# A hybrid decoder trunk on eight cores: order of the start-up squares, place of four row loads, order of the last norms

## The edit

Tile 0's squares come ahead of softplus on ScalarE, and their sum ahead of the constants on VectorE. The loads of tile 1's rows, and what stands behind them on SyncE's queue, wait for the weights `d_xa[1]` (step 2's) instead of `d_xb[0]` (step 0's). Tile 1's squares move from steps 1 and 2 to the ends of steps 2 and 3, and its norm from steps 4 to 6 to steps 5 and 6. In the second phase the norm of the last unit but one comes behind the additions of the last unit, and the last unit's norm and store are cut in two halves of 512 columns.

```diff
-SQUARES = {1: [4, 5], 2: [6, 7]}
+SQUARES = {2: [4, 5], 3: [6, 7]}
...
-RSTD = {3: 1}
+RSTD = {4: 1}
...
-SPREAD1 = 4
+SPREAD1 = 5
...
-NORMS = {4: [(1, 0), (1, 1)], 5: [(1, i) for i in (2, 3, 4)], 6: [(1, i) for i in (5, 6, 7)]}
+NORMS = {5: [(1, i) for i in range(4)], 6: [(1, i) for i in range(4, 8)]}
...
 # SyncE
                 for i in range(8):
                     load_xT(0, i)
-                e.wait_ge(d_xb[0], 16)
+                e.wait_ge(d_xa[1], 16)
                 for i in range(4, 8):
                     load_xin(i)
...
-                        e.dma_start(out=y_d[seq, r0:r0 + U, :], in_=xr[a][:]).then_inc(d_y[a], 16)
+                        if t - 2 < NU - 1:
+                            e.dma_start(out=y_d[seq, r0:r0 + U, :], in_=xr[a][:]).then_inc(d_y[a], 16)
+                        else:
+                            e.dma_start(out=y_d[seq, r0:r0 + U, 0:512], in_=xr[a][:, 0:512]).then_inc(d_y[a], 16)
+                            e.wait_ge(v_y, t)
+                            e.dma_start(out=y_d[seq, r0:r0 + U, 512:D], in_=xr[a][:, 512:D]).then_inc(d_y[a], 16)
...
 # ScalarE
                 e.dma_start(out=cst[:, 0:NCST], in_=cst_d).then_inc(d_cst, 16)
+                (the 8 squares of xT0 here)
                 e.wait_ge(d_cst, 16)
                 (softplus: Exp, Ln)
-                (the 8 squares of xT0 here)
...
                     for i in SQUARES.get(q, ()):
-                        square(i)
+                        if i >= 8:
+                            square(i)
...
                         e.activation(out=xcb[q % 2][:], in_=bx[q % 4], func=AF.Copy).then_inc(a_xcb, 1)
+                    for i in SQUARES.get(q, ()):
+                        if i < 8:
+                            square(i)
...
 # VectorE: the 7 additions of tile 0's squares move ahead of the wait for d_cst; and
+                def final(i, hs):
+                    e.wait_ge(p_r3, 2 * i + 2)
+                    e.scalar_tensor_tensor(out=xr[i % 5][:, hs], in0=xr[i % 5][:, hs], scalar=stat2[:, 3, i:i + 1], in1=fg[:, hs],
+                                           op0=ALU.mult, op1=ALU.mult).then_inc(v_y, 1)
...
-                        e.wait_ge(p_r3, 2 * i + 2)
-                        e.scalar_tensor_tensor(out=xr[i % 5][:], in0=xr[i % 5][:], scalar=stat2[:, 3, i:i + 1], in1=fg[:],
-                                               op0=ALU.mult, op1=ALU.mult).then_inc(v_y, 1)
+                        if i < NU - 2:
+                            final(i, slice(0, D))
+                        if i == NU - 1:
+                            final(i - 1, slice(0, D))
+                            final(i, slice(0, 512))
+                            final(i, slice(512, D))
```

More of the change, by code:

```diff
@@ L436, in _ @@
                         e.wait_ge(v_y, t - 1)
-                        e.dma_start(out=y_d[seq, r0:r0 + U, :], in_=xr[a][:]).then_inc(d_y[a], 16)
+                        if t - 2 < NU - 1:
[4 more added lines that the diff above has]
+                            e.dma_start(out=y_d[seq, r0:r0 + U, 512:D], in_=xr[a][:, 512:D]).then_inc(d_y[a], 16)
                 for a in range(5):
-                    e.wait_ge(d_y[a], 16 * len(range(a, NU, 5)))
+                    e.wait_ge(d_y[a], 16 * (len(range(a, NU, 5)) + (a == (NU - 1) % 5)))
             @block.gpsimd
@@ L733, in _ @@
                 e.dma_start(out=cst[:, 0:NCST], in_=cst_d).then_inc(d_cst, 16)
[L734 to L737, removed]
                 for i in range(8):
@@ L743, in _ @@
                     e.activation(out=sq0[i % 2] if i else rbc[:], in_=xT0[i], func=AF.Square, scale=D ** -0.5).then_inc(a_s0, 1)
+                e.wait_ge(d_cst, 16)
+                e.activation(out=cst[:, TMP:TMP + 8], in_=cst[:, LAM:LAM + 8], func=AF.Exp, scale=-1.0).then_inc(a_sp, 1)
+                e.wait_ge(a_sp, 1)
+                e.activation(out=cst[:, TMP:TMP + 8], in_=cst[:, TMP:TMP + 8], func=AF.Ln, bias=1.0).then_inc(a_sp, 1)
                 bank = filled1(e, "rb", 0)
@@ L890, in _ @@
                 e.tensor_copy(out=ident[:], in_=identf[:]).then_inc(v_id, 1)
+                for i in range(1, 8):
+                    e.wait_ge(a_s0, i + 1)
+                    if i >= 2:
+                        e.wait_ge(v_s0, i - 1)
+                    e.tensor_tensor(out=rbc[:], in0=rbc[:], in1=sq0[i % 2], op=ALU.add).then_inc(v_s0, 1)
                 e.wait_ge(d_cst, 16)
@@ L898, in _ @@
                                 op0=ALU.mult).then_inc(v_ch, 1)
[L899 to L903, removed]
                 for i in range(8):
```

## The computation

```
h = rmsnorm(x, norm_g)                       # x: 16 x 2048 x 1024
z = h @ w_in -> xa, ga, xb, gb, ma, mb       # 40 blocks of 128 columns
ya = rg_lru(causal_conv4(xa), w_a, w_x, softplus(-lam)) * silu(ga)
yb = scale * (group_linear(multi_window_mean(xb) - xb)) * silu(gb)
m  = sigmoid(ma) * (ya @ P_lru) + sigmoid(mb) * (yb @ P_pool)
x  = x + m @ w_out
x  = x + sigmoid(rmsnorm(x, ple_norm_g) @ w_pg) * (p @ w_pe)
y  = rmsnorm(x, final_g)
```

## Baseline

| | |
|---|---|
| time, median of 3 | 1106.01 us (1103.99 to 1106.67) |
| profiled execution: its time, its span on the slowest core | 1103.9 us, 1102.3 us |
| PE busy | 1036.1 us, 94% |
| DVE busy | 873.7 us, 79% |
| ACT busy | 713.7 us, 65% |
| POOL busy | 368.1 us, 33% |

### One profiled run, no edit

One profiled execution on the slowest core, in us unless ns is written; L12 is line 12 of the kernel. 1 busy time (PEld: TensorE's weight loads), 2 busy tenths in 40 slices (PEclk: granted clock), 3 DMA queues, 4 the chain that ended last, 5 costly groups with the idle time before them and its releaser, 6 DMA issues.

```text
span 1102.3 us, 19171 instructions; the slowest of 8 cores (1096.5 to 1102.3 us)
## 1 busy us (share of the span) xinstructions
PE 1036.1 (94%) x4906; PEld 470.1 (43%) x4906; DVE 873.7 (79%) x1171; ACT 713.7 (65%) x1127; POOL 368.1 (33%) x618
## 2 busy tenths in 40 slices
PE   2776899999999999999999999999999999999994
PEld 0322344444444444444444444444444444444441
DVE  4599999799888979988987998788336777777775
ACT  3878877778677777776777677775114555555553
POOL 6446434234223423322342332241002333333331
PEclk9999999999999999999999999999999999999997
DMA  8999554375557321332331211111755555555542
GB/s 152 222 188 180 135 143 123 99 93 159 128 86 164 105 88 58 115 115 68 97 115 49 77 54 44 39 59 58 221 168 158 176 171 159 173 178 159 173 133 79
DMA packets 72922, 136.69 MB, mean 124 GB/s; under 512 B 7136, under 2 KB 35936, under 8 KB 72672
## 3 DMA queue, kind: packets, MB, share of 16 engines
q1 hardware_dynamic: 60848, 114.33, 33.7%
q0 software_dynamic: 11824, 21.11, 13.8%
q10 hardware_dynamic: 144, 0.04, 0.0%
HBM read 128.23 MB, written 33.04 MB: 146 GB/s over the span
## 4 chain that ended last, share of the span: by engine, by line
PE 79%; DVE 7%; issue 5%; DMA 5%; ACT 2%; POOL 1%; DVEq 0%; SPq 0%; ACTq 0%; POOLq 0%
PE ps L600 53%; PE qs L691 10%; PE qs L707 10%; DMA xT<-xT 2%; DVE bx L914 2%; PE qs L714 2%; DMA w_f_sb<-w_in 2%; PE ps L637 2%; PE tp L678 1%; DVE bx L956 1%; DVE thg L968 1%; DVE mT L946 0%; DVE hT L875 0%; DVE bx L1005 0%; PE ps L657 0%
## 5 line engine op out<-in xcount | busy, mean ns | idle before, releaser
L600 PE MATMUL ps<-hT,w_f_sb 128*128 128x512 bf16 x1536 | 361.7, 385 | 15.9 <-DMA w_f_sb<-w_in 5.9
L600 PEld LDWEIGHTS ps<-hT,w_f_sb 128*128 128x128 bf16 x1536 | 150.9, 99 | 207.4 <-issue 35.0
L914 DVE SCALAR_TENSOR_TENSOR bx<-xs,cst,bx 128x512 f32<-128x512 f32 x192 | 185.8, 968 | 58.6 <-ACT bx L772 44.6
L600 PE MATMUL ps<-hT,w_m_sb 128*128 128x512 bf16 x1024 | 231.5, 379 | 0.0
L600 PEld LDWEIGHTS ps<-hT,w_m_sb 128*128 128x128 bf16 x1024 | 100.0, 98 | 121.0 <-issue 0.9
L552 POOL TENSOR_SCALAR be<-be 128x512 f32<-128x512 f32 x64 | 64.5, 1008 | 205.4 <-ACT be L796 196.4
L707 PE MATMUL qs<-w_pg_sb,x1nT 128*128 128x512 bf16 x512 | 122.5, 383 | 0.0
L600 PE MATMUL ps<-ya,w_p 128*128 128x512 bf16 x512 | 120.9, 379 | 0.0
L691 PE MATMUL qs<-w_out_sb,mI 128*128 128x512 bf16 x512 | 115.6, 379 | 0.1
L768 ACT ACTIVATE xs<-ps 128x512 f32<-128x512 f32 x64 | 38.1, 596 | 106.0 <-PE ps L600 106.0
L963 DVE TENSOR_TENSOR_SCAN be<-ba,carry,bx 128x512 f32<-128x512 f32 x64 | 84.5, 1320 | 14.7 <-DVE bx L956 14.2
(11 more groups left out here) (108 smaller groups left out, 1639.6 us busy)
## 6 DMA issues: line engine op xcount, KB each, us to landing
w_p<-scr_wp SPq DMA_DIRECT2D x56, 384.0 KB, 3.4
xr<-x SPq DMA_DIRECT2D x32, 512.0 KB, 4.0
y<-xr SPq DMA_DIRECT2D x32, 512.0 KB, 2.6
xT<-xT SPq DMA_DIRECT2D x56, 256.0 KB, 6.0
xin<-x SPq DMA_DIRECT2D x24, 512.0 KB, 4.4
m_scr<-mT SPq DMA_DIRECT2D x64, 128.0 KB, 1.7
mI<-m_scr SPq DMA_DIRECT2D x16, 512.0 KB, 5.2
w_f_sb<-w_in POOLq DMA_DIRECT2D x12, 512.0 KB, 36.8
```

The source lines that it names most:

```text
L600: ins = e.matmul(bank[:], lhsT=w[:, k, :], rhs=src[:, k, :], start=(k == 0), stop=(k == nk - 1))
L914: e.scalar_tensor_tensor(out=bx[q % 4], in0=xs[:, tap:tap + T], scalar=col(CW + tap * 8 + s), in1=bx[q % 4], op0=ALU.mult, op1=ALU.add).th ...
```

## A guess before measuring

The change acts at the two ends, where TensorE is not full; the long middle only shifts with the start. 1106.0 - 2.2 (end) - 2.3 (start) = 1101.5 us, between 1097 and 1106.5.

## Measured

New time over old: 1.0035, so close to no change.

The changed kernel takes 1109.84 us in the median against 1105.95 us before; the ratio is 1.0035, with a 95% interval of 1.0026 to 1.0044. The medians hold a few disturbed executions, in which the cores of one die ran longer at a lower granted clock; every ratio here is taken over undisturbed ones alone, run beside the kernel before on the same chip. The profiled execution took 1110.2 us with a span of 1108.6 us on its slowest core, core 1, which was also the slowest core of the profile before.

A forecast was written before the change was run, and what follows sets the result against it.

The forecast's parts named there:

- The end: 2.2 us, "nearly sure": Kernel's end: moving the last-but-one unit's norm saves about 1.7 us, halving the last norm and store perhaps 0.5 us.
- The wait for step 2's weights goes: Start: with the rows behind them, step 2's weights land some 4 us sooner, ending TensorE's 3.68 us wait.
- I expect 2.3 us of the 3.7 to survive.: Start: 2.3 us of the weight-wait gain remains after tile 1's moved squares on nearly full ScalarE and possibly late rows.
- the sum: Whole kernel: 1106.0 less 2.2 us at the end and 2.3 us at the start gives 1101.5 us.
- The way to slower: Start: SyncE's queue ten us later stalls ScalarE about 4 us at rows and step 5's row tile; near 1110 us; slower 0.12.
- Tile 0's squares ahead of softplus gain nothing certain: Start: ScalarE's table load at 7.40 us waits for x's first block instead of constants, landing at about the same time.

The follow-up runs named there:

- both delays removed by order alone: Changed kernel, rows left late: step 5's row tile loaded ahead of x blocks 4 to 7, spread behind step 5's products for r and i; ratio 0.9990.

## Review

### Why the prediction was wrong

The main cause of the slower time is the start, which lost about 6.5 us while the end gave 2.7 us back. Two delays make that loss, and either alone is enough for most of it: the spread of tile 1's norm, at the head of step 5 before its input was ready, held up step 5, and the row loads, released ten us later, held up steps 5 to 8. The changed kernel took 1.0035 times the time before. With the row loads put back alone it still took 1.0026; with the spread moved behind step 5's other products alone, 1.0025; with both, 0.9977, the same as the end of the change alone on the kernel before, 0.9976. That two-by-two comparison is what shows the cause. It also clears a third suspect: with both undone, tile 1's squares and norms still stand in their later steps, and no loss clear of the noise is left.

*The end: 2.2 us, "nearly sure".* Right in size and in most of its mechanism. The forecast was 1.7 us from the norm of the last unit but one, moved behind the last unit's additions, and 0.5 us from halving the last norm and store. The change's end alone on the kernel before measured a ratio of 0.9976, 2.7 us. The trace shows where 1.8 us of it come from: the last square follows the one before it by 4.76 us instead of 6.53 us, since the 1.28 us norm no longer stands ahead of the additions. The halves are not seen: from the last square to the end that kernel takes 8.0 us and the kernel before 7.9 us. The store of half the bytes, issued at 1099.44 us, ended 4.16 us later at 1103.6 us; the whole one had taken 4.24 us from its issue at 1098.06 us.

*The wait for step 2's weights goes, once the rows are released behind them.* Right. TensorE's 3.68 us wait vanished and step 2's first product was copied by ScalarE 3.1 us sooner (37.1 instead of 40.3 us, mean of the cores).

*"I expect 2.3 us of the 3.7 to survive."* This is the step that failed: for tile 1's squares and the late rows the prediction took 1.4 us off the gain, and the start lost 6.5 us instead. At step 3 only 0.4 us were left (49.2 instead of 49.5 us), because at the end of step 2 ScalarE waited 2.4 us for the late rows. It took two squares of 1.04 us there, as in the kernel before; the two at the end of step 3, where the kernel before has none, put step 4 behind by 1.1 us (57.9 instead of 56.8 us, means of the cores). The gain was spent. And the account stopped there, at the engine that does the squares. It did not follow what comes of them.

*What the sum put at nothing: the chain behind the squares.* The last square ended at 57.9 us instead of 46.4 us. Behind it GpSimd computes the statistics and four diagonals, TensorE spreads these with small products, and in the program these products stand at the head of step 5, ahead of the step's own. In the kernel before they stood at the head of step 4, and TensorE already waited 1.45 us for the diagonals there: there was no slack. The change moves them by one step, some 9.5 us (56.8 to 66.3 us in the kernel before), but the diagonals were ready 13.4 us later (64.62 instead of 51.27 us). TensorE stood 4.09 us for them, and step 5 reached ScalarE 3.7 us late (70.0 instead of 66.3 us), in good part because TensorE's clock was lower behind that wait (the last section has the numbers). The prediction gave the later norm no price. It is a wait in the in-order program of an engine that has other work behind it. Moving the spread behind the step's products for r and i, with the row loads put back, removed this delay at once (step 5 at 66.4 us).

*The way to slower: all of SyncE's queue ten us later, two stalls of ScalarE of 4 us, near 1110 us.* The sum put these stalls at nothing. As a rival the mechanism was right, and the chance of a slower kernel, 0.12, was much too low. The row tile of step 5, the first rows of the next tile for ScalarE to square, took 33.5 us to land where it had taken 32.2 us, from an issue 10.4 us later (45.63 instead of 35.27 us). Both facts could be had from the rows before: the queue works in order and the loads behind the rows keep their durations, so that tile had to land near 78 us (35.27 plus some ten plus 32.2), and ScalarE had squared it at 72.28 us before. The stalls came to 12.2 us over four steps, against 1.4 us before, for in the program each tile's load begins only when the tile before it has been squared. The measured 1109.84 us agrees with the 1110 us only by luck, since this delay undone alone gave back 1 us: the other stood behind it.

The Trainium skill, DMA: Bandwidth & Descriptors, section Queues, rings and completion order, says that each DMA engine takes turns, packet by packet, between the queues that have work. By that, holding one queue back speeds the other only for as long as it is held. The traces agree: the blocks of `w_f_sb` issued in the first 60 us, step 2's among them, landed in a median of 27.6 us instead of 36.8 us, the later ones of `w_m_sb` in 75.6 us instead of 77.1 us, and the rows took 13.2 us instead of 12.9 us once released.

*Tile 0's squares ahead of softplus gain nothing certain.* Right. The table load began at 7.23 us, on the first block of x, instead of 7.40 us, and the first square at 8.52 instead of 9.12 us, and whatever that gave, step 3 was no more than the 0.4 us named above sooner.

What stays open is whether late rows could pay with every load in its best place. With both delays removed by order alone and the rows left late, the kernel took 0.9990 of the time before, 1.5 us more than with the end of the change alone; ScalarE then stood 5.30 us for the second row tile instead of the first. The intervals (0.9977 to 1.0003 and 0.9965 to 0.9986) overlap a little: no gain of the late rows is seen, and that they cost 1.5 us is not beyond doubt.

### What to carry to other kernels

When work is moved to a later step, follow its result through every engine to the in-order program in which someone waits for it, and read how soon it was ready before: slack at the producer says nothing about the consumer. When a load is released later, add the delay to the landing of everything behind it in the same queue, and compare each landing with the time of its first use. When undoing one suspect changes little, undo both before giving it up: two delays in the same stretch hide each other.

### What the runs showed of the hardware that had not been expected

The four diagonals took GpSimd 4.96 us in the changed kernel and 2.35 us in the kernel before, for the same instruction and size. The view of this tile gives least, median and greatest duration in ns, first before, then after:

```profile
L523 POOL TENSOR_SCALAR dgr<-identf,stat x4: 595/596/609, 48.9 to 50.7; 128x128 f32<-128x128 f32 x4
```

```profile
L528 POOL TENSOR_SCALAR dgr<-identf,stat x4: 943/1280/1493, 59.7 to 63.1; 128x128 f32<-128x128 f32 x4
```

What VectorE did meanwhile differs. Before, it was idle from 45.6 to 51.13 us; after, it ran through the stretch, with instructions that read two tiles in SBUF (timeline after):

```profile
59.70 2.46 DVE L924 SCALAR_TENSOR_TENSOR bx<-xs,cst,bx 128x512 f32<-128x512 f32 x3
...
62.07 0.69 DVE L966 SCALAR_TENSOR_TENSOR bx<-bx,be 128x512 f32<-128x512 f32 x1
...
62.93 1.28 DVE L973 TENSOR_TENSOR_SCAN be<-ba,carry,bx 128x512 f32<-128x512 f32 x1 [0.17 <-DVE bx L966]
```

That VectorE is the reason is argued from this coincidence and was not tried by itself. The Trainium skill, SBUF — State Buffer, section Who interferes with whom, says that a VectorE instruction with two inputs in SBUF contends with a GpSimd instruction that reads SBUF. The longer durations above agree with that. Whatever the reason, the norm's later place cost twice: it began later, and its GpSimd part took 2.6 us longer.

TensorE's granted clock also fell where the stalls were: its mean between 55 and 83 us was 0.74 after and 0.94 before, a mixture of the two levels of 2.4 and 1.2 GHz. TensorE stood 6.80 us until 56.11 us and 4.09 us until 64.77 us; the clock was at the lower level, 0.50, from 54 to 60 us and again from 64 to 70 us, and 0.93 between. Behind the 4.09 us wait the small products took 421 ns each, against 275 ns before, and 16 of step 5's products 5.54 us, where with both delays undone 16 took 3.62 us. Here the slower clock added to the delay of step 5. An estimate for this core: the small products took 2.04 us instead of 1.13, and the first eight of step 5's some 3.7 us (66.60 to 70.32 us) where eight took 1.89 us at the higher level (at 38.14 us of the same trace). Together that is 2.7 us of the 3.8 us by which step 5 was late here (70.32 instead of 66.52 us), so most of what the wait cost came from the clock behind it.
